# Flips of b between two groups of key products, flips of keys ahead of the attention scores, and the steps for the token ahead spread anew

### What is the reference?

```python
def token_shift(t):
    return jnp.pad(t, ((0, 0), (1, 0), (0, 0)))[:, :-1]
...
    proj = hn @ w_in[l]
    q, k, v, p_rwkv, gates = jnp.split(proj, [...], axis=-1)
    q = rope(rms_norm(q...), positions); k = rope(rms_norm(k...), positions)
    o_att = window_sink_attention(q, k, v, att_sinks[l]) @ w_att_o[l]
...
    xs = p_rwkv + mu * (token_shift(p_rwkv) - p_rwkv)      # needs the token ahead of each token
    r, k, v, xw, xa, xg = jnp.split(xs, [...], axis=-1)
...
    def step(state, inp):                                  # wkv7_scan, 16 heads of 64
        r_t, w_t, k_t, v_t, a_t, b_t = inp
        sa = jnp.einsum('bhij,bhj->bhi', state, a_t)
        state = state * w_t[:, :, None, :] + sa[..., None] * b_t[:, :, None, :] + v_t[..., None] * k_t[:, :, None, :]
        y = jnp.einsum('bhij,bhj->bhi', state, r_t)
...
    h = h + (g_att * o_att + g_rwkv * o_rwkv) @ w_mix_out[l]
    h = h + memory_cross_attention(...); h = h + swiglu(...)
```

### Which lines change?

`fb0` to `fb2` go from behind `v_T` to between `ma3` and `mak0` on TensorE, and `fk0` to `fk2` from behind the scores to ahead of them. The two filling steps ahead of `ma0` go to `o`. VectorE's 32 steps for the token ahead were 4, 4, 6, 6 and four times 3, all ahead of the rope; they become 4, 2, 4, 10, 2, 2 ahead of the rope and 8 behind the shift of xg. ScalarE's 16 steps were 2 ahead of the copy of `v_T`, 2 behind it, then 4, 4, 2, 2 behind `fb0`, `fb1`, `fb2`, `fk0`; they become 2 and 2 around `v_T`, which now follows `fb2`, then 3 each behind `fk0`, `fk1`, `fk2`, `fv0`. The exponentials of the softmax go from behind `fk2` to behind `fv2`.

```diff
--- before.py
+++ after.py
@@ -107,7 +107,7 @@
 
 FILLS = {n: 2 for n in ["ma0", "ma1", "ma2", "ma3", "mak0", "mak1", "mak2", "mak3", "fb0", "fb1", "fb2", "sc0", "sc1", "fk0",
                         "fk1", "fk2"]}
-FILLS |= {"fv0": 2, "fv1": 2, "fv2": 2, "fv3": 2, "o": 1, "nrk": 1}
+FILLS |= {"ma0": 0, "fv0": 2, "fv1": 2, "fv2": 2, "fv3": 2, "o": 3, "nrk": 1}
 for _l in range(1, LEVELS):
     FILLS |= {f"{n}_{_l}": 1 for n in ("x0", "x1", "x2", "x3", "z0", "z2")}
 FILLS |= {"x0_2": 3, "x0_3": 3, "x0_5": 3}
@@ -128,8 +128,8 @@
 
 
 WORKS = (["x_ss"] + [f"k_ss{j}" for j in range(4)] + ["ma0", "ma1", "qk_ss", "qk_ss2", "ma2", "ma3"]
-         + [f"mak{g}" for g in range(4)] + ["rot_q", "rot_k", "v_T"] + [f"fb{j}" for j in range(3)]
-         + ["xg_prev", "sc0", "sc1"] + [f"fk{j}" for j in range(3)] + [f"fv{j}" for j in range(4)]
+         + [f"fb{j}" for j in range(3)] + [f"mak{g}" for g in range(4)] + ["rot_q", "rot_k", "v_T", "xg_prev"]
+         + [f"fk{j}" for j in range(3)] + ["sc0", "sc1"] + [f"fv{j}" for j in range(4)]
          + ["r_prev", "pT0", "pT1", "o"])
 for _l in range(1, LEVELS):
     WORKS += [f"{n}_{_l}" for n in ("x0", "x1", "z0", "x2", "z1", "x3", "z2", "z3")]
@@ -699,6 +699,18 @@
             mm(begin("qk_ss2")[:, 0:256], ones_bd, aqk[:, 512:768], start=True, stop=True).then_inc(s["work_done"], 1)
             products("ma2", A3, A4)
             products("ma3", A3, A4)
+            def flip(name, src, n):
+
+                b = begin_filled(f"{name}{n}")
+                for i in range(8 * n, 8 * n + 8):
+                    p, c = divmod(i, NCH if name == "fv" else NCH - 1)
+                    for q in halves:
+                        last = mm(at64(b, i % 8)[q, :], tok(src, p, c)[q, :], stack[q, :], start=True, stop=True)
+                last.then_inc(s["work_done"], 1)
+
+            for n in range(3):
+                flip("fb", A3, n)
+
             pe.wait_ge(s["prep_k"], 1)
             for g in range(4):
                 products(f"mak{g}", k_til, A4)
@@ -711,19 +723,9 @@
                 last = tr(b[:, u * P:(u + 1) * P], avT[:, u, :], ident)
             last.then_inc(s["work_done"], 1)
 
-            def flip(name, src, n):
-
-                b = begin_filled(f"{name}{n}")
-                for i in range(8 * n, 8 * n + 8):
-                    p, c = divmod(i, NCH if name == "fv" else NCH - 1)
-                    for q in halves:
-                        last = mm(at64(b, i % 8)[q, :], tok(src, p, c)[q, :], stack[q, :], start=True, stop=True)
-                last.then_inc(s["work_done"], 1)
-
+            last_sums("xg_prev", [own_last["xg"][:, i * P:(i + 1) * P] for i in range(2)], 2)
             for n in range(3):
-                flip("fb", A3, n)
-
-            last_sums("xg_prev", [own_last["xg"][:, i * P:(i + 1) * P] for i in range(2)], 2)
+                flip("fk", k_til, n)
             for n in range(2):
                 b = begin_filled(f"sc{n}")
                 pe.wait_ge(s["roped"], 1)
@@ -731,8 +733,6 @@
                     for q in halves:
                         last = mm(b[q, j * P:(j + 1) * P], qT[q, 4 * n + j, :], akT[q, n, :], start=True, stop=True)
                 last.then_inc(s["work_done"], 1)
-            for n in range(3):
-                flip("fk", k_til, n)
             pe.wait_ge(s["v_mixed"], 4)
             for n in range(4):
                 flip("fv", v_fea, n)
@@ -1143,15 +1143,8 @@
                         .then_inc(s["prev_scaled"], 1)
                 scales.n += n
 
-            scale_last(2)
-            fills_before("v_T")
-            b = done("v_T")
-            copy(flat(vnat[:, :, :]), b[:, 0:2 * P]).then_inc(s["vnat_out"], 1)
-            act.wait_ge(s["vnat_out"], 1)
-            act.sem_inc(work_read("v_T"), 1)
-
-
-            scale_last(2)
+
+
             flips = [f"fb{j}" for j in range(3)] + [f"fk{j}" for j in range(3)] + [f"fv{j}" for j in range(4)]
             panels("v", 8)
             for j, name in enumerate(flips):
@@ -1166,9 +1159,18 @@
                 copy(dst, src).then_inc(s["flip_out"], 1)
                 act.wait_ge(s["flip_out"], j + 1)
                 act.sem_inc(work_read(name), 1)
-                if j < 4:
-                    scale_last((4, 4, 2, 2)[j])
-                if name == "fk2":
+                if j == 2:
+                    scale_last(2)
+                    fills_before("v_T")
+                    b = done("v_T")
+                    copy(flat(vnat[:, :, :]), b[:, 0:2 * P]).then_inc(s["vnat_out"], 1)
+                    act.wait_ge(s["vnat_out"], 1)
+                    act.sem_inc(work_read("v_T"), 1)
+                if j == 2:
+                    scale_last(2)
+                if 2 < j < 7:
+                    scale_last(3)
+                if name == "fv2":
                     act.wait_ge(s["shifted"], 1)
                     go(sm[:, 1, :], sm[:, 1, :], ACT.Exp, scale=HD ** -0.5)
                     go(scores_sb, scores_sb, ACT.Exp, scale=HD ** -0.5).then_inc(s["exped"], 1)
@@ -1508,7 +1510,6 @@
                     dve.sem_inc(work_read(name), 1)
 
             merge(0, "ma0")
-            last_token(4)
             merge(0, "ma1")
             last_token(4)
 
@@ -1517,20 +1518,22 @@
             v_.tensor_scalar(aqk[:, 512:768], b2[:, 0:256], 1.0 / HD, EPS, MUL, ADD).then_inc(s["qk_ms"], 1)
             dve.wait_ge(s["qk_ms"], 1)
             dve.sem_inc(work_read("qk_ss2"), 1)
-            last_token(6)
+            last_token(2)
             merge(0, "ma2")
-            last_token(6)
+            last_token(4)
             merge(0, "ma3")
             dve.wait_ge(s["qk_root"], 1)
             qf, kf = flat(qT[:, :, :]), flat(akT[:, :, :])
             v_.scalar_tensor_tensor(qf, qf, pcol("q_gain"), aqk[:, 0:512], MUL, MUL)
             v_.scalar_tensor_tensor(kf, kf, pcol("k_gain"), aqk[:, 512:768], MUL, MUL).then_inc(s["qk_normed"], 1)
+            last_token(10)
             for g in range(4):
                 b = split(done(f"mak{g}")[:, :], 8)
                 v_.tensor_tensor(makT[:, 8 * g:8 * g + 8, :], b, over(up, 8), MUL).then_inc(s["mak_ready"], 1)
                 dve.wait_ge(s["mak_ready"], g + 1)
                 dve.sem_inc(work_read(f"mak{g}"), 1)
-                last_token(3)
+                if g % 2:
+                    last_token(2)
 
             dve.wait_ge(s["qk_normed"], 1)
             dve.wait_ge(s["trig_ready"], 1)
@@ -1554,6 +1557,7 @@
             before_own("xg_prev", lg, 2)
             dve.wait_ge(s["xg_out"], 1)
             shift(lg, 0, 2, CH, lambda j: pcol("mu_g", j), s["xg_mixed"], own_tmp)
+            last_token(8)
 
             for n in range(2):
                 at = slice(4 * n, 4 * n + 4)
```

### Where does the old version spend its time?

One profiled execution on the slowest core, in us unless ns is written; L12 is line 12 of the kernel. 1 busy time (PEld: TensorE's weight loads), 2 busy tenths in 40 slices (PEclk: granted clock), 3 DMA queues, 4 the chain that ended last, 5 costly groups with the idle time before them and its releaser, 6 DMA issues.

```text
span 844.3 us, 14292 instructions; the slowest of 8 cores (830.4 to 844.3 us)
## 1 busy us (share of the span) xinstructions
PE 710.8 (84%) x6318; PEld 402.7 (48%) x6318; DVE 258.2 (31%) x392; ACT 186.9 (22%) x307; POOL 68.2 (8%) x61
## 2 busy tenths in 40 slices
PE   4999999997889999998999999997666666667665
PEld 3877879453455566554465776443122122222111
DVE  3739856789424332113530151200000000000000
ACT  4474844042441112011300111310000000000000
POOL 0445421003500000000000000000000000000000
PEclk9999999998999999999999999999999999999999
DMA  8974557986599896898999999999999999999996
GB/s 262 325 220 165 179 163 226 292 282 195 177 310 337 273 345 241 257 338 289 331 347 338 337 328 338 338 341 334 335 337 334 340 339 338 331 336 342 340 336 229
DMA packets 44397, 250.01 MB, mean 296 GB/s; under 512 B 3952, under 2 KB 4080, under 8 KB 17840
## 3 DMA queue, kind: packets, MB, share of 16 engines
q1 hardware_dynamic: 43744, 246.14, 87.5%
q0 software_dynamic: 448, 2.88, 1.3%
q10 hardware_dynamic: 144, 0.08, 0.0%
HBM read 248.83 MB, written 0.26 MB: 295 GB/s over the span
## 4 chain that ended last, share of the span: by engine, by line
PE 50%; DMA 37%; DVE 8%; issue 2%; ACT 2%; POOL 1%; SPq 0%; DVEq 0%; ACTq 0%; POOLq 0%
PE st L512 19%; DMA ring<-in_panels 15%; PE st L483 6%; PE mb L540 6%; DMA vT<-in_panels 4%; DMA ring<-in_out_panels 4%; DMA gates<-in_panels 4%; DMA MTT<-in_panels 4%; DMA MTT<-in_out_panels 4%; PE st L881 3%; PE st L567 2%; PE st L569 2%; PE st L568 2%; PE st L494 2%; DVE chain L1477 2%
## 5 line engine op out<-in xcount | busy, mean ns | idle before, releaser
L512 PE MATMUL st<-ring,vecs 128*64 128x512 f32 x336 | 80.8, 609 | 25.8 <-DMA ring<-in_panels 25.2
L512 PE MATMUL st<-ring,hn 128*64 128x512 f32 x336 | 85.3, 620 | 2.4 <-DMA ring<-in_panels 2.4
L1707 DVE TENSOR_TENSOR chain<-st,vecs 128x256 f32<-128x256 f32 x11 | 4.7, 424 | 232.2 <-ACT vecs L1283 232.2
L953 ACT ACTIVATE by_tokens<-st,rs 128x512 f32<-128x512 f32 x23 | 15.8, 687 | 198.1 <-PE st L512 198.1
L512 PEld LDWEIGHTS st<-ring,vecs 128*64 128x64 f32 x336 | 23.1, 137 | 73.5 <-issue 43.5
L953 ACT ACTIVATE by_tokens<-st 128x512 f32<-128x512 f32 (+1 forms) x31 | 18.2, 588 | 175.0 <-PE st L512 175.0
L483 PE MATMUL st<-hn,ring 128*128 128x256 f32 (+1 forms) x256 | 45.2, 336 | 11.5 <-DMA ring<-in_panels 9.2
L494 PEld LDWEIGHTS st<-cst,by_tokens 128*64 128x64 f32 x856 | 35.8, 141 | 38.2 <-issue 28.1
L567 PE MATMUL st<-whi,xhi 128*128 128x512 f32 x128 | 51.3, 401 | 2.3 <-DVE wlo L1337 1.8
L569 PE MATMUL st<-wlo,xhi 128*128 128x512 f32 x128 | 49.9, 390 | 0.0
L568 PE MATMUL st<-whi,xlo 128*128 128x512 f32 x128 | 49.9, 390 | 0.0
(11 more groups left out here) (342 smaller groups left out, 1005.1 us busy)
## 6 DMA issues: line engine op xcount, KB each, us to landing
ring<-in_panels SPq DMA_DIRECT2D x133, 1024.0 KB, 16.5
vecs<-in_panels SPq DMA_DIRECT2D x25, 1024.0 KB, 23.5
MTT<-in_panels SPq DMA_DIRECT2D x14, 1024.0 KB, 28.2
kT<-in_panels SPq DMA_DIRECT2D x11, 1024.0 KB, 19.4
vT<-in_panels SPq DMA_DIRECT2D x11, 1024.0 KB, 20.7
hn<-in_panels SPq DMA_DIRECT2D x10, 1024.0 KB, 32.7
ring<-in_out_panels SPq DMA_DIRECT2D x10, 1024.0 KB, 34.4
gates<-in_panels SPq DMA_DIRECT2D x6, 1024.0 KB, 33.8
```

Of the source, the lines that this page charges most:

```text
L512: last = mm(b[halves[k % 2], :], tokens(k), columns, start=k < 2, stop=k >= kd - 2)
L953: go(by_tokens[:, n % 2, 0:w], bank(f"{name}_raw{c}")[:, 0:w], ACT.Copy, scale=1.0 if scale is None else scale)\
```

### How long did it take before?

| | |
|---|---|
| time, median of 3 | 842.43 us (838.67, 842.43, 842.49) |
| profiled execution | 846.07 us, span of its slowest core 844.3 us |
| spans of the cores | 830.4 to 844.3 us |
| mean granted clock of the cores | 0.98 to 0.996 |
| busy: TensorE / VectorE / ScalarE / GpSimd | 710.8 / 258.2 / 186.9 / 68.2 us |
| DMA | 250.01 MB, 296 GB/s on average |
| chain that ended last | TensorE 50%, DMA 37%, VectorE 8% |

### What did the forecast say?

The prediction took the ring of panel slots to bound the kernel where the change acts. It summed 214 + 23 + 13.9 + 8.3 = 259.2 against 252.40, 6.8 us later, counted one for one: 849 us, range 837 to 856.

### What happened to the run time?

The edit cost 2.1% of the run time.

The changed kernel takes 1.0208 times as long as the kernel before, 95% interval 1.0145 to 1.0272; on the 842.46 us of before that is 860 us. The interval lies clear of 1; whether the loss is more than 2% it leaves open. In three of its five executions one die ran at a lower clock, which raises the plain median to 878.08 us; the ratio compares the undisturbed ones (858.46 and 858.99 us here), and the profile after is read on core 3, whose die was undisturbed (span 856.1 us; the same core before 841.7 us).

The account below looks back on a forecast made before the run.

Parts of the forecast that it names:

- Slower, by a chain of hops: Behind VectorE's last step on r, two hops through the last key flip and first value flip, each 11.5 us, delay ScalarE's slot release.
- the estimated landing of 6: In each hop of 11.5 us, a panel's landing takes 6 us, followed by 5.5 us of products, copy and steps.
- VectorE's last step at 214: VectorE's last step on r, behind rope and shift, frees the fourth panel's slot at 214, against 206.9 before.
- gapless work end at 209: VectorE's 45.4 us of nearly gapless work, begun 6.9 us earlier, would end at 209; waits for TensorE make it 214.
- The tail of 22.2 us from ScalarE's last step to the attention output: Behind ScalarE's last step, a transfer of 13.9 us, then 8.3 us until TensorE reaches the attention output at 259.2.
- The saved waits: On TensorE, pairwise products need no fill ahead, up to 6.89 us, and a turn's wait of 4.14 us for ScalarE goes.
- One for one to the end: Behind this stretch TensorE paces the panels until transfers saturate, so the attention output's shift of 6.8 us counts fully.
- The forecast of 849 us: Whole kernel at 849 us, range 837 to 856; chances faster 0.24, same 0.12, slower 0.64.

### Why the direction was right and the size wrong

The main cause of the 2.1% is the new spread of the steps for the token ahead. Eight of VectorE's steps, moved behind the rope and the shift, free late the slots of the last panels of r that they read, and ScalarE's steps, moved in groups of three behind flips that must first be filled from a panel that goes into a slot freed so late, make the queue wait for two more landings. TensorE's waits for panels between 205 and 273 us rose from 2.1 to 19.0 us (means of the cores). With VectorE's eight steps put back ahead of the rope and ScalarE's ahead of or just behind the first key flip, and nothing else altered, these waits fell to 1.3 us and the ratio to the kernel before went from 1.0208 to 1.0049 (1.0033 to 1.0066). With ScalarE's early copy of xg and the earlier exponentials as well, and ScalarE's steps gathered still closer, it was 0.9968 (0.9949 to 0.9986): the new order of the products that was left is no loss.

Point by point:

- **Slower, by a chain of hops.** Right, and nearly in its numbers. The forecast put 23 us from VectorE's last step on r to ScalarE's last step; on the mean of the cores it was 23.3 us (218.3 to 241.6), with transfers of 7.06 and 6.06 us in the chain of core 3 against the estimated landing of 6. The sum alone would prove little, for the kernel before has 23.0 us between the same two steps (205.6 to 228.6), though no core of it waits for a panel on TensorE between 205 and 233 us; the chain of core 3 shows the hops themselves, the third key flip behind the first landing and the first value flip behind the second, as forecast.
- **VectorE's last step at 214.** This was the step that failed. It ended at 218.3 on average. The forecast had gapless work end at 209 and put VectorE's waits for TensorE at the 5 us from there to 214; from the first merge of pairwise products to that last step they were 12.2 us on the mean of the cores. It took the pairwise products' missing fill as a pure gain, and did not see what else goes by that count: with two fills fewer ahead, ScalarE's copy of the sums of xg no longer falls due before its logarithm, exponential and sine. TensorE, which turns those sums from tokens to features, waited 3.96 us for that copy ahead of the fourth group of pairwise products, and VectorE waited behind TensorE. With that copy alone moved up again VectorE's waits were 6.5 us, its last step ended at 213.6 on average, and the ratio was 1.0153 (1.0116 to 1.0191), some 855 us on the same base (842.46 times 1.0153). So even with this step where the forecast had it the kernel lost more than the forecast 6.8 us; its attention output came at 262.8 against the forecast 259.2, by the tail below.
- **The tail of 22.2 us from ScalarE's last step to the attention output.** Too short: 25.3 us on average (241.6 to 266.9). On core 3 the transfer in it was shorter than forecast (11.60 against 13.9 us), but what came behind it took 15.3 us (255.08 to 270.39) against 8.3. There TensorE waited 2.05 us for probabilities, since the exponentials now stood behind the third flip of values, and 24 small products for g2 took 5.22 us at half clock, against 2.79 us in the kernel in which the steps, the copy and the exponentials were put back and the new order kept. This wait stands on all eight cores of every kernel that was run with the late exponentials (1.6 to 2.1 us) and on none of the others. How much of the tail the exponentials alone make was not run by itself; in the kernel before, core 3 ran its products here at half clock too (0.57 granted from 245 to 260 us), without this wait.
- **The saved waits.** They came, in part: the wait of over 4 us for ScalarE's copy of r went, and the merge of the first products began 4.4 us earlier on the mean of the cores (169.5 to 165.1), where 6.9 had been counted. None of it reached the attention output, for TensorE then stood 19.0 us before empty slots.
- **One for one to the end.** Nearly: the attention output was 15.7 us later on the mean, the time 17.5 us longer.
- **The forecast of 849 us** was thus 11 us short of 860. It moved the attention output by 6.8 us, and the runs by 15.7 (251.2 to 266.9, means of the cores). Of the 8.9 us between, VectorE's last step makes 5.6 (12.7 us later, 205.6 to 218.3, where 7.1 were forecast, 206.9 to 214) and the tail 3.6 (2.7 us longer, 22.6 to 25.3, where 0.9 shorter was forecast, 23.1 to 22.2); the hops take 0.3 off.

That VectorE's late release carried everything is ruled out: in the kernel before, with only those eight steps moved, VectorE ended even later (220.4) and the time rose by only 0.48% (0.21 to 0.74). That ScalarE's groups alone carried it is ruled out less sharply: with VectorE's steps put back the single time was 1.2% above the kernel before, with hops of 24.7 us still there. With ScalarE's steps alone put back it was 1.7% above, also a single time, but that edit brought in a wait of 4.0 to 4.4 us of its own, so the times do not separate the two shares. The waits for panels say more: 19.0 us in the changed kernel, 10.3 with VectorE's steps alone put back, 10.1 with ScalarE's alone, 1.3 with both. By these each engine's new placing makes about half of the waits. They do not turn into time one for one: in the kernel before with only VectorE's eight steps late they were 12.0 us, at 0.48% more time. So how the 2.1% divides between the two engines stays open.

### What carries over to other kernels?

Where a ring of buffers is filled in a fixed order, draw for each slot who frees it last, and what that step itself waits for; if its wait ends with a product that is filled from a panel behind the same slot, a whole landing is paid at each turn of the loop. Work that is "only spread out" must not be put behind a consumer of what it frees. And a count of fills that also triggers another engine's copies moves those copies too: here a change of two fills put a copy of 0.4 us behind three table functions.

### What did the runs show of the hardware?

VectorE's step on a panel took 0.76 us alone and 1.65 us while GpSimd added: in the changed kernel's chain on core 3 the last two of eight took 1.83 and 1.65 us, just when GpSimd began at 216.20.

```profile
215.40 0.77 DVE chain L1479
216.18 1.83 DVE chain L1479
218.04 1.65 DVE chain L1479
```

```profile
216.20 4.61 POOL L437 TENSOR_TENSOR chain<-chain 128x512 f32<-128x512 f32 x3 [7.02 <-ACT chain L1142]
```

The Trainium skill, "SBUF — State Buffer", section "Who interferes with whom", says that a VectorE instruction with two SBUF inputs contends with a GpSimd instruction that reads SBUF; this trace agrees, 0.76 against 1.65 us. So work moved between ScalarE and GpSimd's chain also sets VectorE's pace: with ScalarE's steps gathered early, three of VectorE's steps took 4.16 us where 2.33 us were usual (core 3; GpSimd was adding from 188.23 to 207.9 us):

```profile
194.28 4.16 DVE L1479 SCALAR_TENSOR_TENSOR chain<-ring,hn,chain 128x512 f32<-128x512 f32 x3
```

TensorE's clock stayed at its lower level through a stretch in which the engine shows busy all the time. Up to the end of the wait of 2.05 us for the probabilities the granted clock on core 3 of the changed kernel was 0.97 on the mean, close to the full 2.4 GHz; behind that wait it was 0.50, 1.2 GHz, for 9.5 us:

```profile
258.00:263.40 5.40, 3.44 (x74) 2.99 (x72) 2.79 (x5) 3.52 (x5) 0.00 (x0) 0.97 1.02 325
263.50:273.00 9.50, 9.50 (x66) 8.78 (x68) 3.74 (x12) 2.38 (x4) 0.00 (x0) 0.50 0.99 336
```

In that stretch 32 small products took 1.91 to 1.98 us that take 1.15 us at the full clock, as they did on all eight cores of the kernel in which this wait was gone. So a wait here can cost more than its own length. The Trainium skill, "TensorE: Matmul & The Clock Gate", section "Part 1: The HAM clock gate", has the engine at 1.2 GHz when idle and back at 2.4 GHz once it is busy; the trace agrees with the fall behind a wait, but here the low level lasted through 9.5 us that the profile counts as fully busy.
